# Softmax reciprocals folded into the TensorE turn of the probabilities, with the heads' and the embedding's instruction order changed

### What does this kernel compute?

```python
s = jnp.einsum('bqhd,bkhd->bhqk', qc, kb).astype(jnp.float32) * ATTN_SCALE + bias
s = jnp.where(valid, s, NEG_INF)
w = jax.nn.softmax(s, axis=-1).astype(vb.dtype)
return jnp.einsum('bhqk,bkhd->bqhd', w, vb)
...
mix = chunk_attention(h, b_w_q[j], b_rel_bias[j], k_pad, v_pad) @ b_w_o[j]
x = x + mix
x = x + hier_moe(rmsnorm(x, norm_ffn[i]), moe_w_group[i], ...)      # top-1 group, top-2 experts, SwiGLU
x = x + (p[i] @ ple_w_proj[i]) * jax.nn.sigmoid(rmsnorm(x, norm_ple[i]) @ ple_w_gate[i])
```

### What does the change do?

The reciprocals are no longer multiplied into the probabilities by ScalarE. GpSimd writes the identity scaled by the reciprocals into `diag`, and `turn_probs` becomes a float32 matmul of the unscaled probabilities with `diag` where it was a transpose. In the first half the last pair's turns and one `p_v` are put between pieces of the last value projection. In the second half six pieces of the first output projection go between pairs and two into the last pair. VectorE makes five of the eight low pieces of that block before `attended`, and splits the first half's attention result after head 8 instead of ahead of the second half. In both layers the embedding's second column half goes ahead of the ranks on TensorE, and on ScalarE an Exp on one column and the copies of the first half move ahead, the scaling of `hn[:, 1]` behind.

```diff
+            for n in range(B_HEADS):
+                pool.wait_ge(rec_ready, n + 1)
+                if n >= 2:
+                    pool.wait_ge(pT_ps, n - 1)
+                for t in range(NT):
+                    last = pool.tensor_scalar(diag[n % 2][:, t], ident[:], s_rec[:, n, t:t + 1], None, ALU.mult)
+                last.then_inc(diag_ready, 1)
             normalise(1)
...
                 roots(stage)
-                act.wait_ge(rstd_ready, stage + 1)
-                act.activation(hn[:, 1], hn[:, 1], ACT.Copy, scale=rstd[:, 1:2]).then_inc(normed_1, 1)
+                act.activation(spare[:, 7 + layer:8 + layer], ones[:, 0:1], ACT.Exp)
+                projected(layer, 0, 0)
                 act.wait_ge(dif_ready[layer], 1)
                 for t in range(NT):
                     act.activation(g_exp[:, t], g_dif[:, t], ACT.Exp,
                                    accum_out=g_sum[:, t]).then_inc(rexp_done[layer], 1)
-                projected(layer, 0, 0)
+                projected(layer, 0, 1)
                 act.wait_ge(dif_ready[layer], 2)
                 act.activation(top_x, top_d, ACT.Exp).then_inc(rexp_done[layer], 1)
-                projected(layer, 0, 1)
+                act.activation(hn[:, 1], hn[:, 1], ACT.Copy, scale=rstd[:, 1:2]).then_inc(normed_1, 1)
...
-            def weigh(n):
...
-                exps(first)
-                exps(first + 1)
-                weigh(first)
-                for n in range(first + 1, end):
-                    weigh(n)
-                    if n + 1 < end:
-                        exps(n + 1)
+                for n in range(first, end):
+                    exps(n)
...
             softmaxes(1)
+            high(act, ("b", 9), range(5))
             act.wait_ge(oa_ps, 4)
             load_p(1)
-            high(act, ("b", 9), range(PIECES))
+            high(act, ("b", 9), range(5, PIECES))
...
+            def split_first_half():
+                dve.wait_ge(qkv_ps, 12)
+                dve.wait_ge(oa_ready, 2)
+                for c in (slice(0, 2), slice(2, 4)):
+                    step.link(dve.tensor_copy(hT_hi[:, c], oT[:, c]))
+                    dve.tensor_tensor(hT_lo[:, c], oT[:, c], hT_hi[:, c].bitcast(F32),
+                                      ALU.subtract).then_inc(ot_ready, 1)
...
                     turned(n)
+                    if n == HALF_B:
+                        split_first_half()
                     if n == first + 4:
                         attended(2 * h)
+                    if n == end - 1:
+                        low(dve, ("b", 8 + h), range(5))
                 attended(2 * h + 1)
-                if h == 0:
-                    low(dve, ("b", 8))
...
-            low(dve, ("b", 9))
+                low(dve, ("b", 8 + h), range(5, PIECES))
...
                 embedding(0, 0)
                 embedding(0, 1)
+                embedding(1, 0)
+                embedding(1, 1)
                 pe.wait_ge(chosen_ready[layer], 1)
...
-                embedding(1, 0)
-                embedding(1, 1)
...
-                pe.wait_ge(weighed, n + 1)
+                pe.wait_ge(diag_ready, n + 1)
...
-                for m in range(3):
+                for m, t in enumerate((1, 1, 0)):
                     to = P * ((m + 1) % 3)
-                    last = pe.transpose(pb[:, 2, to:to + P], probs[n % 2][:, P * m:P * m + P], ident[:])
+                    last = pe.matmul(pb[:, 2, to:to + P], probs[n % 2][:, P * m:P * m + P], diag[n % 2][:, t],
+                                     start=True, stop=True)
...
-            def heads(h, before_last=None):
+            def heads(h, beside):
                 base, end = HALF_B * h, HALF_B * h + HALF_B
-                for n in range(base, end, 2):
-                    if n + 2 < end:
-                        q_k(n + 2)
-                    elif before_last:
-                        before_last()
+                for n in range(base, end - 2, 2):
+                    q_k(n + 2)
+                    beside(n - base)
                     turn_probs(n)
                     if n > base:
                         p_v(n - 2)
                     turn_probs(n + 1)
+                beside(HALF_B - 2)
                 p_v(end - 2)
...
+            def last_pair(n, c, at):
+                if c == at[0]:
+                    turn_probs(n)
+                elif c == at[1]:
+                    p_v(n - 2)
+                elif c == at[2]:
+                    turn_probs(n + 1)
+            def last_values(n):
+                if n == HALF_B - 2:
+                    pe.wait_ge(s_ready, 8)
+                    project_qkv(5, free_none, lambda c: last_pair(n, c, (1, 2, 4)))
+            def first_mixed(n):
+                u = {2: (0, 1), 4: (2, 3), 6: (4, 5)}.get(n, ())
+                if u:
+                    add_mixed("b", 8, 2, u)
+                if n == HALF_B - 2:
+                    turn_probs(HALF_B + n)
+                    p_v(HALF_B + n - 2)
+                    add_mixed("b", 8, 2, (6, 7))
+                    turn_probs(HALF_B + n + 1)
...
-            heads(1, lambda: add_mixed("b", 8, 2, range(0, 4)))
-            add_mixed("b", 8, 2, range(4, 8))
+            heads(1, first_mixed)
```

More of the change, by code:

```diff
@@ L155, in build @@
         ms_0 = sb("ms_0", [P, NT])
-        spare = sb("spare", [P, 7])
+        spare = sb("spare", [P, 9])
         ms = sb("ms", [P, NT])
@@ L232, in build @@
         s_rec = view(5984, 32).rearrange("p (h t) -> p h t", t=NT)
+        diag = [hn_flat[:, D + 256 * h:D + 256 * h + 256].rearrange("p (t q) -> p t q", t=NT) for h in range(2)]
         oT = hn_flat.rearrange("p (c s) -> p c s", c=NC)
@@ L292, in build @@
         injected = sem("injected")
-        rec_ready, weighed = sem("rec_ready"), sem("weighed")
+        rec_ready, diag_ready = sem("rec_ready"), sem("diag_ready")
         pre_ready, fin_0, fin_1 = sem("pre_ready"), sem("fin_0"), sem("fin_1")
@@ L1589, in _, with project_qkv @@
             transposes_by_feature(3)
-            def project_qkv(n, free):
+            def project_qkv(n, free, behind=None):
                 kind, first = QKV[n][1], QKV_BANKS[n]
-                project = by_token if kind == 2 else by_feature
+                key, x_set, banks = ("b", 2 + n), 2 if kind == 0 else 3, (first, first + 1)
                 if n == 1:
                     pe.wait_ge(ht_ready, split_at(3, NC - 1))
-                for last in project(("b", 2 + n), 2 if kind == 0 else 3, (first, first + 1), free):
+                if kind == 2:
+                    made = by_token(key, x_set, banks, free, behind)
+                else:
+                    made = by_feature(key, x_set, banks, free)
+                for last in made:
                     last.then_inc(qkv_ps, 1)
@@ L1666, in _ @@
             q_k(0)
-            def last_values():
-                pe.wait_ge(s_ready, 8)
-                project_qkv(5, free_none)
+            def last_pair(n, c, at):
[18 more added lines that the diff above has]
+                    turn_probs(HALF_B + n + 1)
             heads(0, last_values)
```

### What does the profiler show before the change?

The page is one execution under the profiler, slowest core; times in us unless marked ns, Lnnn a source line. Parts: engine busy times, 40 slices in busy tenths (PEclk is TensorE's granted clock), DMA queues, the critical chain, the costliest instruction groups (busy, mean ns, idle before and its releaser), DMA issues.

```text
span 1339.4 us, 20844 instructions
## 1 busy us (share of the span) xinstructions
PE 918.8 (69%) x8853; PEld 614.8 (46%) x8853; DVE 352.0 (26%) x829; ACT 348.4 (26%) x756; POOL 13.8 (1%) x29
## 2 busy tenths in 40 slices
PE   7998985565656646555979868856665656575666
PEld 6887853242333424333669646533333323242335
DVE  5755431011011101011654464111110111010125
ACT  6654431010011011001755644201101110010026
POOL 1000000000000000000000000000000000000000
PEclk9989999797788888788989879988978889797889
DMA  9833669999999999999974133899999999999981
GB/s 353 303 120 126 249 253 422 422 419 420 419 420 422 418 424 418 420 423 402 323 246 152 70 126 134 326 421 421 416 419 424 421 420 420 420 422 420 422 344 47
DMA packets 82784, 457.73 MB, mean 342 GB/s; under 512 B 9320, under 2 KB 11904, under 8 KB 66304
## 3 DMA queue, kind: packets, MB, share of 16 engines
q1 hardware_dynamic: 79920, 453.37, 84.0%
q10 hardware_dynamic: 2768, 2.88, 0.8%
HBM read 455.19 MB, written 1.05 MB: 341 GB/s over the span
## 4 chain that ended last, share of the span: by engine, by line
PE 46%; DMA 39%; DVE 6%; ACT 3%; issue 3%; SPq 3%; DVEq 0%; ACTq 0%
DMA ring<-in_moe_w_up_dram 36%; PE pb L1546 11%; PE pb L1319 7%; PE pb L1301 7%; PE pb L1522 5%; PE acc L1573 4%; PE pb L1564 4%; PE acc L1338 3%; SPq L428 3%; DMA ring<-in_ple_w_gate_dram 2%; PE pb L1482 1%; PE pb L1611 1%; DVE w_lo L398 1%; DVE hT_lo L911 1%; PE pb L1551 1%
## 5 line engine op out<-in xcount | busy, mean ns | idle before, releaser
L1546 PE MATMUL pb<-ring,work 128*32 128x256 f32 x4096 | 299.9, 457 | 252.1 <-DMA ring<-in_moe_w_up_dram 251.8
L1546 PEld LDWEIGHTS pb<-ring,work 128*32 128x32 f32 x4096 | 164.8, 131 | 381.5 <-issue 335.6
L1129 DVE TENSOR_TENSOR work<-work,pb 128x128 f32<-128x128 f32 x64 | 18.4, 288 | 521.3 <-ACT work L759 521.3
L759 ACT ACTIVATE work<-pb 128x128 f32<-128x128 f32 x64 | 17.8, 278 | 496.8 <-PE pb L1546 496.8
L1564 PE MATMUL pb<-ring,work 128*32 128x256 f32 x2048 | 123.8, 382 | 25.0 <-ACT work L761 25.0
L398 DVE TENSOR_TENSOR w_lo<-ring,w_hi 128x512 fp32r<-128x512 f32 x176 | 114.7, 690 | 68.8 <-ACT w_hi L389 65.1
L389 ACT ACTIVATE w_hi<-ring 128x512 fp32r<-128x512 f32 x176 | 104.7, 631 | 90.2 <-PE pb L1301 40.1
L1134 DVE COPY work<-pb 32x256 f32<-32x256 f32 x128 | 54.3, 424 | 178.4 <-PE pb L1564 177.6
L1564 PEld LDWEIGHTS pb<-ring,work 128*32 128x32 f32 x2048 | 61.6, 109 | 68.6 <-ACT work L761 31.2
L766 ACT ACTIVATE work<-pb 32x256 f32<-32x256 f32 x128 | 47.8, 373 | 134.4 <-PE pb L1564 132.8
L1522 PE MATMUL pb<-work,hn 128*128 128x128 f32 x512 | 65.3, 290 | 16.1 <-issue 16.0
(11 more groups left out here) (227 smaller groups left out, 949.6 us busy)
## 6 DMA issues: line engine op xcount, KB each, us to landing
ring<-in_moe_w_down_dram SPq DMA_DIRECT2D x64, 2048.0 KB, 28.9
ring<-in_moe_w_gate_dram SPq DMA_DIRECT2D x64, 2048.0 KB, 30.8
ring<-in_moe_w_up_dram SPq DMA_DIRECT2D x64, 2048.0 KB, 30.8
ring<-in_a_w_in_dram SPq DMA_DIRECT2D x7, 2048.0 KB, 17.1
ring<-in_ple_w_gate_dram SPq DMA_DIRECT2D x4, 2048.0 KB, 27.9
ring<-in_w_kv_dram SPq DMA_DIRECT2D x4, 2048.0 KB, 27.1
ring<-in_a_w_o_dram SPq DMA_DIRECT2D x2, 2048.0 KB, 18.7
ring<-in_b_w_q_dram SPq DMA_DIRECT2D x2, 2048.0 KB, 20.6
```

Of the source, the lines that this page charges most:

```text
L1546: last = pe.matmul(pb[SLOTS * g:SLOTS * g + SLOTS, 2, 0:256], xg[:, c, at:at + SLOTS], ring[:, s_gate:s_gate + 2, cut:cut + P], start=c == ...
```

### What were the times without the change?

| | |
|---|---|
| time, median of 3 (range) | 1340.89 us (1340.61 to 1341.29) |
| profiled execution, its own time / its span | 1341.24 us / 1339.4 us |
| granted TensorE clock, mean | 0.877 |
| TensorE / VectorE / ScalarE / GpSimd busy | 69% / 26% / 26% / 1% |
| chain that ended last, by engine | PE 46%, DMA 39%, DVE 6%, ACT 3% |
| expert stages, DMA | about 420 GB/s in every full slice |
| idle of the DMA engines between prefetch and stream | 827 to 841 us (layer 1): 0 to 1 GB/s |
| GpSimd `tensor_scalar` of 128x1024 (`normalise`) | 2.85 us |
| attention heads and output projection | 741 to 819.5 us |

### What did the forecast say?

Bounds: layer 1's attention chain over TensorE and VectorE, and the expert weight streams. 4 + 2 - 3.5, about 2.5 us gained, and a little more for TensorE's clock, gave 1337.9 us, range 1332.5 to 1342.5.

### What happened to the run time?

Slower: a run takes 1.1% more time than it did.

The changed kernel takes 1355.19 us (median of 4 runs, 1352.97 to 1356.06); the kernel before took 1340.75 us in the runs beside it. The ratio is 1.0111, with a 95% interval of 1.0094 to 1.0129: 14.4 us slower. The profiled execution took 1356.06 us, with a span of 1354.2 us and a mean granted clock of 0.873.

What follows compares the result with a forecast made beforehand.

Steps and rivals of the forecast that it cites:

- The attention's 4 us: Layer 1's attention: earlier second-half scores and pieces filling gaps, against dearer turns and the split after head 8; 4 us gained.
- dearer turns: Both halves of the heads: three float32 matmuls replace three transposes; 16 turns cost 3 to 6 us, partly hidden.
- The way to the other side: Dearer turns at half clock in both halves eat attention's gain, layer 0 loses 3.5 us: about 1343.9 us; slower, chance 0.14.
- fill gaps now: Second half of the heads: output pieces that took 5.5 us in front of the last pair now run in gaps.
- A little more if filled gaps hold TensorE's clock up: Heads: filled gaps may keep TensorE's clock higher, a little gain beyond the sum of about 2.5 us.
- The gain ahead of the second half: Low pieces and split mostly move beside the last value projection, so second-half scores start about 4.5 us earlier.
- GpSimd's diagonals take as long: Heads: ScalarE's scaling goes, but GpSimd's making of the diagonals takes the same time.
- Layer 0's routing: Layer 0's entry to the experts: two more embedding blocks delay ranks, gather and stream by about 3.5 us, lost.
- the weight stream carries the shift through: Expert stages stream weights at about 420 GB/s; moving the first slot's freeing moves the end one for one.
- Layer 1's gain of 2 us: Layer 1's routing: embedding fills TensorE's wait for the choice, gather starts about 2.5 us earlier; 2 us gained.

### Why was the prediction wrong?

The forecast was 1337.9 us, 3 us faster: 4 us gained in the attention, 2 in layer 1's routing, 3.5 lost in layer 0's, and half a microsecond for a higher TensorE clock. The kernel became 14.4 us slower. The attention's 4 us come out if the parts are put together as 4.5 us from an earlier second half, 5.5 us from output pieces that fill gaps, less 4.5 us for dearer turns and 1.5 us for splitting the first half's result behind head 8. By the traces of the two kernels the attention lost 8.8 us instead, and the two entries into the experts, 4.9 lost and 1.1 gained, 3.8 us. The way to the other side was priced at 1343.9 us, but the attention's gain gone, with 2 us gained and 3.5 lost elsewhere, makes 1342.4; and it held only the dearer turns, not the order of the pieces.

**The main cause is the new order in the second half of the heads.** With TensorE's and VectorE's old order there put back, and all else as changed, the kernel took 1347.3 us in place of 1355.2: 7.9 us of the 14.4, the largest part. The stretch from the second half's first scores to the end of the output projection was 39.6 us before, 51.1 us after, and 41.1 us with the two orders put back. With TensorE's order put back alone the kernel took 1350.9 us, 4.3 us less than the changed kernel, and VectorE's made the other 3.6; each of these two has about 2 us of noise. By the traces they are 5.7 us and, net of what it gains in the first half, 2.1 us. The embedding's order (5.8 to 7.0 us) and the fold (5.3 us) are the other costs; together the three exceed the loss, since other moves in the attention gained 5.2 us.

**The step that failed first: output pieces "fill gaps now".** The forecast counted the pieces, 5.5 us in front of the last pair, as work taken off the path and left out what the others had covered. Before, four pieces ran behind the last `p_v` while VectorE split the last result and made low pieces for the next block. The change spends all eight pieces earlier, and puts five low pieces (3.1 us on VectorE) ahead of that last split. TensorE then stands idle for 3.5 us, and runs the first 12 instructions or so of the next block at about half clock; the block takes 13.7 us. With four pieces moved behind the heads again, the wait is gone, the block runs at full clock and the stretch falls by 3.5 us. The rest of TensorE's part, 2.2 us, stays with the pieces between the pairs. Its cause is read from the trace and was not tested further: the first two pieces took 5.2 us where 2.95 is the time at full clock, one group of score matmuls after a wait of 2.0 us, and they held up a turn whose diagonal had been ready for 5.4 us. ScalarE can't exponentiate the head after next until that turn has freed its buffer, so it was idle for 6.7 us meanwhile.

**"A little more if filled gaps hold TensorE's clock up" was wrong in sign.** The same instructions kept TensorE busy for 42.1 us in that stretch in the changed order, and for 36.5 us with TensorE's and VectorE's order put back; the granted clock was 0.83 and 0.93. Both slow groups of output pieces stand behind waits, of 2.0 and 3.5 us. That agrees with the Trainium skill, page "TensorE: Matmul & The Clock Gate", Part 1 ("The HAM clock gate"): the throttled state is the default and activity lifts it. How much of the lower clock belongs to which wait stays open: with four pieces moved behind the heads the first two pieces still took 5.0 us, behind a wait of 1.3 us.

**The gain ahead of the second half was right in kind, and then partly given back.** Splitting the first half's result behind head 8, and most low pieces beside the value projection, brought that half's end forward: it took 40.8 us with the fold alone and 35.1 in the changed kernel, 5.8 us gained (the forecast said 4.5). But the split behind head 8 and the five low pieces lie on the chain of the second half, where VectorE's order costs 4.2 us against the 2.0 us that it gains in the first. The forecast had 1 to 2 us for the split and nothing for the low pieces at the end.

**The fold cost what the upper part of its range said.** Put alone on the old kernel, GpSimd's diagonals and the matmul turns took 1345.1 us, 5.3 us more than before; by its trace 3.2 and 3.0 us more in the two halves. The prediction had 3 to 6 us for the turns, "partly hidden". The 16 turns kept TensorE busy for 7.4 us more, and 6.2 us of that reached the two halves, so little of it was hidden. One turn took 1.65 us at half clock where the prediction had about 1.3; at full clock, from its start to the next instruction's, it took 0.67 us as predicted, for 0.33 us with transposes. "GpSimd's diagonals take as long" missed as well: 1.18 us for the two diagonals of a head, where ScalarE took 0.80 for the scaling. In the waits of TensorE that made 2.0 us for 1.2. The Trainium skill, page "Perfetto Trace Analysis", section on transposes, advises a transpose rather than a standard matmul; this trace agrees, 0.55 us for three transposes against 0.94 for three float32 matmuls at full clock. The 5.3 us of the fold and the 5.8 us gained in the first half nearly cancel.

**Layer 0's routing was right in kind and too small.** The extra embedding block delayed the ranks by 3.4 us, as forecast (3.5). Left out was what follows: the block had filled the time in which VectorE builds the gather matrices. Without it TensorE is idle for 3.6 us, and the gather ran for 5.5 us in place of 3.8 (granted clock 0.69 in that window). The gather began 3.2 us later and took 1.6 us longer, together 4.9 us. Nothing won it back, since the experts' stretch of layer 0 is 454.3 to 454.6 us long in all eight traces: the weight stream carries the shift through, as the prediction said.

**Layer 1's gain of 2 us came out as nothing.** The gather did start 3.0 us earlier, but behind the same kind of idle gap, and took 5.5 us for 3.6; net 1.1 us against the kernel before. With the embedding put back in the changed kernel this entry took 28.6 us, with the new order 28.7, and with the fold alone on the old kernel, in the old order too, 28.6. The 29.9 us of the kernel before hold a slow stretch of their own (granted clock 0.63 from the ranks to the gather), and the order itself is worth nothing here.

**By the times the embedding's order costs more than its entries show.** Put back, it gave 7.0 us; made alone on the old kernel, it cost 5.8. The two entries account for 5.0 us of the first and 3.4 us of the second. In the first comparison the dense stretch between, the same instructions in both, was 3.8 us shorter in the profiled executions; in the second it was not longer. That stretch, with the same instructions in all, took 102 to 106 us over the eight traces, with a granted clock of 1.00 in one and 0.81 in another over its first 18 us. Whether the later start of that stretch brings about the lower clock or it was chance stays open.

**Sum.** In medians: second half's orders 7.9, embedding 5.8 to 7.0, fold 5.3. From that goes what the other moves gained: with the second half's orders put back, the two halves of the heads took 78.2 us by trace, and with the fold alone 83.4, so 5.2 us. That leaves 13.8 to 15.0 us, against 14.4 measured. The parts were measured from different starting kernels, and each has about 2 us of noise, so this is a check and not a proof that they add up.

### What carries over to other kernels?

Before moving work into a gap, look at what that work covers where it stands now: a block that hides another engine's preparation leaves a wait when it goes, and TensorE pays a second time by running slower after the wait. In an in-order queue, independent work belongs behind whatever frees the next engine, and enough of it should be kept for the hand-over at the end of a stage. Where a constant stream follows, as the experts' 454.3 us here, a delay at its entry is not won back, so a reordering that helps one layer must be costed in each layer on its own.

### What did the runs show of the hardware?

- After a TensorE gap of 3.3 to 3.6 us the same 32 gather instructions took 5.47 us in both layers (granted clock 0.69), against 3.57 to 3.84 us without the gap; in one run 6.73 us.
- Twelve instructions of the output projection (128x512) took 2.95 us at a granted 1.00 and 5.22 us at 0.54.
- Three float32 matmuls of 128x128 took 0.94 us at full clock and 1.65 at half, three transposes of the same size 0.55 and 0.90.
- GpSimd wrote a 128x128 float32 diagonal in about 0.6 us (1.18 us for two in a row), while 128x1024 took it 2.85 us: the small one costs 1.7 times as much for each element.
